# The gate's units of the adaptive norm in pairs behind every fourth dense unit

### Which function is being tuned?

```python
mod = jnp.einsum('bd,de->be', jax.nn.silu(c), w_ada) + b_ada          # 9 rows of c, D = 2048, 3*D columns
shift, scale, gate = jnp.split(mod, 3, axis=-1)
h = rmsnorm(x, ln_gain) * (1 + scale[:, None]) + shift[:, None]
proj = jnp.einsum('btd,de->bte', h, w_in)                             # 2048 x 8336
q_a, ckv, krope, g_a, q_b, k_b, v_b, q_i, k_i, w_i, g_b = jnp.split(proj, split_at, axis=-1)
...
o_a = ...   # latent attention of the q_a heads over ckv and krope, softmax
o_b = ...   # sparse attention: index scores, top-k keys, softmax with relative bias
y = jnp.concatenate([rmsnorm(o_a, out_gain_a) * jax.nn.silu(g_a),
                     rmsnorm(o_b, out_gain_b) * jax.nn.silu(g_b)], axis=-1)
out = jnp.einsum('bte,ed->btd', y, w_out)
return x + gate[:, None] * out, new_rows                              # then a final rmsnorm
```

### Which lines change?

The gate units stand in pairs behind every fourth dense unit, as long as more than three are left. With 60 dense units in that stretch this makes 15 pairs; 2 units are left behind them instead of 3. Where two gate units stand next to each other ahead of the last dense unit, the first one's row of steps is moved to the front of the second one's row. The numbers of the units by which steps are placed move by at most one.

```diff
@@ units()
     for n, u in enumerate(dense):
         out.append(u)
-        if n % 2 and len(gate) > TAIL:
-            out.append(gate.pop(0))
+        if n % 4 == 3 and len(gate) > TAIL:
+            out += [gate.pop(0), gate.pop(0)]
     out += gate
@@ plan()
     put(w0, ("ld_gate", 0))
     put(w0, ("ld_fgain", 0))
+
+    for u in range(LAST_UNIT["gb", 3]):
+        if all(CHUNKS[UNITS[v][0]][0] == "gate" for v in (u, u + 1)):
+            rows[u + 1] = rows[u] + rows[u + 1]
+            rows[u] = []
     return rows
```

### What does the profiler show before the change?

The page is one execution under the profiler, slowest core; times in us unless marked ns, Lnnn a source line. Parts: engine busy times, 40 slices in busy tenths (PEclk is TensorE's granted clock), DMA queues, the critical chain, the costliest instruction groups (busy, mean ns, idle before and its releaser), DMA issues.

```text
span 1035.7 us, 14400 instructions
## 1 busy us (share of the span) xinstructions
PE 954.8 (92%) x5851; PEld 821.7 (79%) x5851; DVE 419.0 (40%) x857; ACT 338.3 (33%) x621; POOL 91.3 (9%) x165
## 2 busy tenths in 40 slices
PE   3799689999999999999999999999998999699995
PEld 0466377899998788888998998899887897588884
DVE  2223243336431244432325712368334353863453
ACT  2332242333312243223314522333322244542332
POOL 1000013102100000111111100010011001300000
PEclk9999799999999999999999999999999999899998
DMA  8999946565533234564336665345657428764323
GB/s 320 385 313 354 329 162 184 144 156 152 154 112 92 68 94 134 153 190 138 115 100 217 208 203 167 104 133 184 224 166 236 157 83 298 207 203 136 122 62 122
DMA packets 128402, 183.28 MB, mean 177 GB/s; under 512 B 29408, under 2 KB 79256, under 8 KB 127184
## 3 DMA queue, kind: packets, MB, share of 16 engines
q1 hardware_dynamic: 115744, 138.71, 43.1%
q0 software_dynamic: 12592, 43.65, 12.6%
HBM read 171.80 MB, written 10.52 MB: 176 GB/s over the span
## 4 chain that ended last, share of the span: by engine, by line
PE 82%; DMA 5%; DVE 4%; ACT 4%; issue 2%; SPq 2%; POOL 1%; ACTq 0%; POOLq 0%; DVEq 0%
PE proj L1606 32%; PE proj L1617 31%; DMA raw<-in_w_in 2%; SPq L637 2%; PE bankO L1597 1%; PE bankO L1695 1%; PE bankO L1704 1%; PE bankO L1920 1%; PE proj L1597 1%; DMA raw<-in_w_ada 1%; PE bankS L1821 1%; DVE w_lo L1187 1%; ACT w_hi L859 1%; PE bankT L1836 1%; PE bankO L1798 1%
## 5 line engine op out<-in xcount | busy, mean ns | idle before, releaser
L1187 DVE TENSOR_TENSOR w_lo<-raw,w_hi 128x1024 fp32r<-128x1024 f32 (+2 forms) x168 | 198.6, 1186 | 241.0 <-ACT w_hi L859 240.3
L859 ACT ACTIVATE w_hi<-raw 128x1024 fp32r<-128x1024 f32 (+2 forms) x168 | 171.8, 1027 | 220.8 <-PE proj L1606 130.9
L1606 PE MATMUL proj<-w_hi,hT_hi 128*128 128x512 f32 (+2 forms) x528 | 207.6, 393 | 24.7 <-DVE w_lo L1187 12.7
L1617 PE MATMUL proj<-hT_hi,w_hi 128*128 128x384 f32 x640 | 222.1, 347 | 1.1 <-ACT misc L859 1.1
L1617 PE MATMUL proj<-hT_hi,w_lo 128*128 128x384 f32 x640 | 214.5, 335 | 0.0
L1617 PE MATMUL proj<-hT_lo,w_hi 128*128 128x384 f32 x640 | 214.4, 335 | 0.0
L1606 PE MATMUL proj<-w_hi,hT_lo 128*128 128x512 f32 (+2 forms) x528 | 202.9, 384 | 0.0
L1606 PE MATMUL proj<-w_lo,hT_hi 128*128 128x512 f32 (+2 forms) x528 | 202.6, 384 | 0.0
L1606 PEld LDWEIGHTS proj<-w_hi,hT_hi 128*128 128x128 f32 x528 | 102.0, 193 | 46.8 <-DVE w_lo L1187 15.7
L1617 PEld LDWEIGHTS proj<-hT_hi,w_hi 128*128 128x128 f32 x640 | 120.6, 188 | 9.1 <-issue 7.0
L1617 PEld LDWEIGHTS proj<-hT_lo,w_hi 128*128 128x128 f32 x640 | 120.6, 188 | 0.7 <-issue 0.2
(11 more groups left out here) (308 smaller groups left out, 936.3 us busy)
## 6 DMA issues: line engine op xcount, KB each, us to landing
raw<-in_w_in SPq DMA_DIRECT2D x104, 512.0 KB, 3.8
raw<-in_w_ada SPq DMA_DIRECT2D x128, 256.0 KB, 6.6
raw<-in_w_ada SPq DMA_DIRECT2D x32, 512.0 KB, 3.8
raw<-in_w_out SPq DMA_DIRECT2D x32, 512.0 KB, 3.8
raw<-in_w_in SPq DMA_DIRECT2D x32, 256.0 KB, 3.2
raw<-in_w_in SPq DMA_DIRECT2D x32, 128.0 KB, 2.5
wuk<-in_w_uk POOLq DMA_DIRECT2D x16, 256.0 KB, 3.7
kload<-in_cache_dsa_k POOLq DMA_DIRECT2D x8, 512.0 KB, 5.0
```

Source lines behind the costliest of these rows:

```text
L859: return nc.scalar.activation(out, in_, func, scale=scale, **kw)
L1187: V.tensor_tensor(w_lo[:, u % RAW, 0:w], raw[:, u % RAW, 0:w], w_hi[:, n % SPLIT, 0:w].bitcast(F32), ALU.subtract).then_inc(lo_ready, 1)
L1606: ins = mm(banks[t][:, 0:ncol], a[:, kt, rows], w[:, n, :], start=first and n == m == 0, stop=final and n == per - 1 and m == 2)
L1617: ins = mm(banks[blk][:, 0:TOK], w[:, n, cols], a[:, kt, :], start=first and n == m == 0, stop=final and n == per - 1 and m == 2)
```

### What were the times without the change?

| | before |
|---|---|
| time, median of 3 runs | 1039.85 us (1036.28 to 1043.31) |
| the profiled execution, its time | 1037.61 us |
| its span | 1035.7 us |
| TensorE busy | 954.8 us (92%) |
| VectorE busy | 419.0 us (40%) |
| ScalarE busy | 338.3 us (33%) |
| GpSimd busy | 91.3 us (9%) |
| TensorE's share of the chain that ended last | 82% |
| TensorE busy from 500 to 740 us | 236.7 of 240 us |
| TensorE busy from 740 to 840 us | 93.1 of 100 us |
| TensorE busy from 880 to 905 us | 16.1 of 25 us |
| mean granted TensorE clock | 0.976 |

### What was expected?

TensorE was taken to bound the kernel from about 500 to 880 us. Pairing's -4.8 us and lost cover's +4 us sum to -0.8 us; with the likeliest case put slightly under that, the forecast was 1038 us, range 1031 to 1046.

### What happened to the run time?

The edit cost 1.1% of the run time.

The changed kernel takes 1051.12 us (median of 4 runs, 1047.91 to 1053.08) against 1039.53 us of the kernel before (4 runs). The ratio is 1.0106, 95% interval 1.0073 to 1.014: slower by about 11 us. All ratios here are formed over the runs of both kernels, and are not the quotient of the two medians, from which they differ by up to 0.3%.

What follows compares the result with a forecast made beforehand.

Steps and rivals of the forecast that it cites:

- A pair of gate units saves 0.34 us of TensorE: Dense stretch: two adjacent gate units take less TensorE time than two lone ones; fourteen pairs ahead of last dense unit, -4.8 us.
- The lost cover: Attention steps: two rows run with no matmul work between them; +0.34 us a pair by cover, +4 us set in all.
- three others: The pair where first transposed keys are followed at once by their scores, and two pairs in index scores: +1 us together.
- The other engines matter only where TensorE waits for a softmax: From about 500 to 880 us: TensorE bounds the kernel, dense matmuls following each other at 0.17 us.
- the splits ahead of the second row: Merged rows: two splits by ScalarE and VectorE may delay the second row's softmax by part of 2 x 1.19 us.
- The strongest way to a slower time: Six pairs each wait a softmax plus both splits, less 1.5 us overlap: some 19 us less 4.8 us, giving 1054 us.

### Why was the prediction wrong?

The prediction was 1038 us, a little faster than before, with a range to 1046 us; the time is 1051.12 us, about 11 us slower than before. The main cause of the loss is that two things ride on the new order and together cost 14.6 us where 4 us had been set. First, the splits of the dense weights, which ScalarE and VectorE do ahead of use (`w_hi` and `w_lo`), come too close to their use and in front of other steps: 0.75% or 7.8 us, as with the splits put back two dense units ahead the changed kernel took 1041.45 us. Second, rows of dependent steps meet: 0.65% or 6.8 us, as with the rows unmerged it took 1044.5 us. The us of a cost are its difference of ratios to the kernel before, turned at 1039 us; the medians alone give 9.7 and 6.6 us.

- *A pair of gate units saves 0.34 us of TensorE, 4.8 us in all.* This held. A pair costs 1.20 us in the trace, two single ones 1.54 us. The pairs alone, with rows apart and splits far, brought 0.35% or 3.6 us (medians 1035.41 against 1038.78 us). The interval of that gain is 1.6 to 5.7 us, and 4.8 us lie in it.
- *The lost cover costs 1 us for each of three pairs in softmax pipelines, and 1 us for three others.* This is the term that failed, +4 us against 14.6 us. The merging was priced by cover lost (TensorE's work under which the other engines finish a step), 0.34 us a pair. In the samples' sparse attention TensorE also waited 0.86 and 1.59 us for the values, whose one buffer comes free only with the products of the step before, and 2.15 us for keys, whose load stood in GpSimd's order behind a load of values. And the pair of transposed keys and their scores, in the group of three set at 1 us together, waited 5.3 us. The loads are a part at most: the order of before with rows merged took 1043.34 us with no more waits for loads than before (1.0 against 1.2 us), but at a granted clock of 0.90 from 740 to 840 us, against 0.95. How the 6.8 us divide stays open.
- *The other engines matter only where TensorE waits for a softmax, and the splits ahead of the second row may hold its softmax up by part of 2 x 1.19 us.* The first half failed, and with it the size of the second: the mechanism was seen and its reach was not. A split also comes nearer to its own dense unit: with only the splits moved, in the order of before, the kernel took 1045.29 us, and TensorE waited 2.73 us for `w_lo` in a place with no softmax: VectorE did another step first, which had waited 3.26 us for GpSimd. Evictions of transposes waited behind splits as well (TensorE waited 2.7 us for the index keys and 5.3 us for the keys; with the splits far 0.8 and 2.2 us). None of that was in the sum. How the 7.8 us divide between the two kinds of wait was not tested.
- *The clock was not in the sum at all.* After the waits the same matmuls ran at a granted 0.50, and the granted clock from 540 to 580 us fell from 1.00 to 0.91. Of the 15.0 us between the spans, 4.2 us are busy time for the same matmuls. In the traces of before and of the kernel with only the splits moved, 3.9 of 7.8 us are such busy time. For the changed kernel's two costs it was not separated.
- *The strongest way to a slower time, six pairs that each wait a whole softmax and both splits, 1054 us.* Close in size, and it named the splits, but not the way: among the new waits of more than 2 us none is for a softmax's probabilities. They are for `w_lo`, for evictions behind splits, and for loads.

ScalarE and VectorE did what stood next in their order, though TensorE waited for the step behind it. The Trainium skill, "PSUM — Partial Sum Buffer", section "Engine vs sequencer instructions", says that their queues are strict FIFO. The trace agrees: the transposes of the first keys ended at about 743.5 us, and ScalarE began their eviction at 744.63 us, behind two splits of 2.00 us together.

### What carries over to other kernels?

A distance counted in loop units changes its meaning when the kinds of the units are reordered: look up how much covering work lies within it at each place, and count in the work that covers. Where an edit of the order carries two or three such effects, build each alone; here one of them gains 3.6 us, and it was hidden under two that cost some 7 us each. The longest new wait in a profile is not its price: with the samples' sparse attention one unit later it fell from 5.3 to 1.1 us, others grew, and the kernel took 1048.38 us (runs from 1045.02 to 1056.5), no gain that the runs can tell from none.

### What was not expected of the hardware?

The clock also fell once without a long wait. In the kernel with the pairs alone, behind a wait of 0.61 us and in a stretch of small matmuls for the index scores, TensorE was busy for 7.88 of 8 us at a mean granted clock of 0.57. The kernel with pairs, rows apart and the splits near has the same matmuls in the same order there, behind the same wait of 0.61 us, at a granted 1.00 (632 to 644 us). The window (us, busy and count by engine, clock, DMA share, GB/s):

```profile
636.00:644.00 8.00, 7.88 (x30) 6.37 (x27) 2.65 (x4) 1.95 (x3) 0.00 (x0) 0.57 0.35 105
```

The engine had run dense matmuls at full clock up to 632 us. So a busy engine is no proof of a full clock, and the matmuls and the wait by themselves do not explain the fall. It may come in some executions only: of the seven runs of this kernel the traced one and one other took 1039.84 and 1039.7 us at a mean granted clock of 0.968 and 0.966, the other five 1033.46 to 1035.88 us at 0.974 to 0.977. Where their clock differed is not known, and the cause stays open.
